# Splitting each weight tile on GpSimd in two whole instructions instead of eight quarters

## The diff under test

`split` on POOL works on whole tiles. Before, the rounding is four instructions of 256 columns and the remainder another four; after, each is one instruction of 1024 columns. The counter `w_hi_done` rises once for each tile instead of four times, and the wait on it is scaled to that. What is computed, the buffers, the order, and the two semaphores that PE waits for are the same; before as after, `ready` rises after the last column of `w_lo`.

```
-                    quarters = [slice(q * DM // 4, (q + 1) * DM // 4) for q in range(4)]
-                    for q in quarters:
-                        nc.gpsimd.tensor_scalar(w_hi[s][:, q], w_raw[s][:, q], 1.0, 0.0, ALU.mult, ALU.add).then_inc(w_hi_done, 1)
-                    pool.wait_ge(w_hi_done, p * 8 + 4 * (s + 1))
-                    for q in quarters:
-                        last = nc.gpsimd.tensor_tensor(w_lo[s][:, q], w_raw[s][:, q], w_hi[s][:, q].bitcast(F32), ALU.subtract)
-                    last.then_inc(ready, 1)
+                    nc.gpsimd.tensor_scalar(w_hi[s][:, :], w_raw[s][:, :], 1.0, 0.0, ALU.mult, ALU.add).then_inc(w_hi_done, 1)
+                    pool.wait_ge(w_hi_done, p * 2 + (s + 1))
+                    nc.gpsimd.tensor_tensor(w_lo[s][:, :], w_raw[s][:, :], w_hi[s][:, :].bitcast(F32), ALU.subtract).then_inc(ready, 1)
```

## What the kernel has to compute

```
xn = rmsnorm(x, g_mix)
u_lru, y_lru, q, k, v, gates = jnp.split(xn @ w_in, IN_SPLITS, axis=-1)
xc, lru_conv_new = causal_dwconv(u_lru, lru_conv_prev, w_lconv, b_lconv)
h, lru_h_new = rg_lru(xc, lru_h_prev, w_a, b_a, w_i, b_i, lam)
br_lru = (h * jax.nn.gelu(y_lru)) @ w_br_lru
...
br_attn = attn_fn(q, k, v, sink) @ w_br_attn
...
x = x + (g[:, :, 0] * br_lru + g[:, :, 1] * br_attn) @ w_out
gate_pre, up = jnp.split(rmsnorm(x, g_ffn) @ w_up, [D_FF], axis=-1)
gc, ffn_conv_new = causal_dwconv(gate_pre, ffn_conv_prev, w_fconv, b_fconv)
x = x + (jax.nn.gelu(gc) * up) @ w_down
```

## Baseline

| | us |
|---|---|
| median of three runs | 1885.27 |
| lowest and highest run | 1883.43 and 1885.86 |
| the profiled execution | 1883.43 |
| its span, first to last instruction | 1881.2 |
| PE busy in the span | 1820.4 |
| POOL busy in the span | 710.1 |
| DVE busy in the span | 659.4 |
| mean granted clock of TensorE | 0.982 of 2.4 GHz |

### One profiled run, no edit

How to read it: one execution, slowest core, us unless ns; L and a number is a source line. 1 busy time by engine, 2 the same in 40 slices (tenths; PEclk the granted TensorE clock), 3 DMA queues, 4 the chain that set the end, 5 groups by cost and what they waited for, 6 DMA issues and landing times.

```text
span 1881.2 us, 30692 instructions
## 1 busy us (share of the span) xinstructions
PE 1820.4 (97%) x11240; PEld 1769.3 (94%) x11240; DVE 659.4 (35%) x1391; ACT 582.6 (31%) x1152; POOL 710.1 (38%) x1160
## 2 busy tenths in 40 slices
PE   4999999999999998999999899999999999999999
PEld 4898888899999898999999899999999999999999
DVE  6504757711145655211435422211222211222211
ACT  4324544400147566111212433300333300333300
POOL 4422111133343443333444544433444433444432
PEclk8999989999999999999998999999999999999999
DMA  3111000011111111111311111111111111111113
GB/s 128 35 34 38 27 24 23 23 48 45 45 48 39 36 39 37 46 45 45 138 45 34 34 45 45 45 45 45 45 45 45 45 45 45 45 48 49 48 45 116
DMA packets 28516, 89.24 MB, mean 47 GB/s; under 512 B 3472, under 2 KB 8496, under 8 KB 28464
## 3 DMA queue, kind: packets, MB, share of 16 engines
q1 hardware_dynamic: 25488, 82.78, 13.7%
q10 hardware_dynamic: 2976, 5.72, 0.9%
HBM read 83.74 MB, written 4.75 MB: 47 GB/s over the span
## 4 chain that ended last, share of the span: by engine, by line
PE 85%; DVE 5%; ACT 4%; issue 3%; POOL 1%; ACTq 0%; DMA 0%; DVEq 0%; POOLq 0%; SPq 0%
PE banks L417 76%; DVE XC L1252 2%; PE banks L547 2%; PE banks L562 2%; PE banks L536 1%; PE banks L503 1%; PE banks L513 1%; PE banks L665 1%; ACT x_hi L756 1%; PE banks L666 1%; POOL x_lo L391 1%; DVE d_lo L1285 1%; DVE FA L1280 1%; DVE FI L1271 0%; ACT FS L934 0%
## 5 line engine op out<-in xcount | busy, mean ns | idle before, releaser
L417 PE MATMUL banks<-x_hi,w_hi 128*128 128x354 f32 (+1 forms) x2352 | 783.7, 333 | 20.1 <-POOL x_lo L391 13.5
L417 PE MATMUL banks<-x_lo,w_hi 128*128 128x354 f32 (+1 forms) x2352 | 772.7, 329 | 0.0
L417 PE MATMUL banks<-x_hi,w_lo 128*128 128x354 f32 (+1 forms) x2352 | 767.9, 326 | 0.0
L378 POOL TENSOR_SCALAR w_hi<-w_raw 128x256 fp32r<-128x256 f32 x560 | 260.9, 493 | 1112.8 <-DMA w_raw<-W 1112.8
L417 PEld LDWEIGHTS banks<-x_hi,w_hi 128*128 128x128 f32 x2352 | 451.1, 192 | 26.2 <-issue 21.1
L417 PEld LDWEIGHTS banks<-x_lo,w_hi 128*128 128x128 f32 x2352 | 451.0, 192 | 3.6 <-issue 1.0
L417 PEld LDWEIGHTS banks<-x_hi,w_lo 128*128 128x128 f32 x2352 | 450.4, 192 | 0.0
L381 POOL TENSOR_TENSOR w_lo<-w_raw,w_hi 128x256 fp32r<-128x256 f32 x560 | 411.4, 766 | 11.7
L417 PE MATMUL banks<-act_hi,w_lo 128*128 128x354 f32 (+1 forms) x576 | 186.8, 324 | 0.0
L417 PE MATMUL banks<-act_lo,w_hi 128*128 128x354 f32 (+1 forms) x576 | 186.7, 324 | 0.0
L417 PE MATMUL banks<-act_hi,w_hi 128*128 128x354 f32 (+1 forms) x576 | 186.4, 324 | 0.0
(11 more groups left out here) (173 smaller groups left out, 1753.1 us busy)
## 6 DMA issues: line engine op xcount, KB each, us to landing
w_raw<-W SPq DMA_DIRECT2D x140, 512.0 KB, 3.4
sqsum<-xT ACTq DMA_DIRECT2D x2, 2120.0 KB, 10.3
o_yT<-resid SPq DMA_DIRECT2D x8, 530.0 KB, 4.9
resid<-xT SPq DMA_DIRECT2D x4, 708.0 KB, 6.7
resid<-xT SPq DMA_DIRECT2D x2, 704.0 KB, 11.1
wabs<-wab ACTq DMA_DIRECT2D x8, 128.0 KB, 2.0
mat<-mats SPq DMA_DIRECT2D x1, 192.0 KB, 5.7
vec<-vecs SPq DMA_DIRECT2D x1, 143.0 KB, 5.6
```

The source lines that it names most:

```text
L378: nc.gpsimd.tensor_scalar(w_hi[s][:, q], w_raw[s][:, q], 1.0, 0.0, ALU.mult, ALU.add).then_inc(w_hi_done, 1)
L417: last = nc.tensor.matmul(out[:, 0:cn], w[s][:, k * P:(k + 1) * P], x[:, k, cc:cc + cn], start=(k == 0 and j == 0), stop=(k == KT - 1 and ...
```

## On the chip

Change in run time: +1.6%.

The changed kernel takes 1911.21 us (median of four runs, 1907.34 to 1916.63) against 1884.35 for the kernel before beside it (four runs, 1874.27 to 1885.86). The ratio is 1.0162, interval 1.0129 to 1.0194: slower by 1.6%. Its profiled execution took 1910.38 us, with a span of 1908.5.

What follows compares the result with a forecast made beforehand. PE was taken as the bound, with LRU-loop turns a ring through PE, ACT and DVE, which POOL holds up. Terms -1.6 + 17.5 + 2.7 + 1.8 + 1.3 + 0.7 + 1.0 = +23.4 gave 1907 us, range 1886 to 1926.

Steps and rivals of the forecast that it cites:

- What PE waits for: y tile of pair 0 and start of the FFN: each split 0.8 us shorter, -1.6 us in all.
- The first split of a turn: LRU loop: whole rounding and remainder hold DVE's short scan and first product, so the three subtractions start 0.6 us later.
- The second split of a turn: LRU loop, at the eighth and ninth taps: 2.5 us a turn, +17.5 us over seven turns.
- the rounding alone hits: LRU loop: only the rounding precedes the ninth tap, 1.4 us a turn; as a rival 1898 us, 20%.
- both hit: LRU loop: rounding holds the eighth tap (+0.8), remainder the ninth (+2.2); 3.6 us a turn.
- a switch: LRU loop: lateness of DVE, 0.64 us, at which the rounding comes ahead of the eighth tap; 0.6 was expected.
- both hit in every turn: Rival, LRU loop: rounding and remainder each hold a tap, 25 us and clock 5: 1917 us (1927 at upper bounds), 20%.
- The clock in the loop: LRU loop: longer PE waits bring two more turns at 1.2 GHz, +2.7 us, bounds 0 and +5.4.
- The start, `w_out`, the second norm, attention: DVE steps held by whole instructions: start +1.8, ahead of `w_out` +1.3, second norm +0.7, attention +1.0 us (bounds 0 and 5).
- The FFN: DVE and POOL mostly idle and banks freed a tile ahead, so 0; without that cover up to 2.2 us per up pair.
- The hold doesn't grow: Rival: POOL gives the port back between pieces, three PE waits shrink by 0.8 us each: 1881 us, no change, 15%.
- The remainder is much cheaper: Rival: whole remainder at its lower bound of 1.39 us, so the loop turns get shorter: 1878 us, 5%.

Runs made afterwards that it cites:

- the halves: Both the rounding and the remainder in two instructions of 512 columns for every tile, against the kernel before: 1887.0 us, ratio 1.0038.
- the run with six increments: Changed kernel, with POOL passing six semaphore increments ahead of the x tile's rounding in each loop turn but the last: 1895.4 us, ratio 1.0083 to the kernel before.
- the kernel that waits a turn too long: Changed kernel, but the x tile's split in the LRU loop waits for the ninth tap of the following turn: 2011.2 us, ratio 1.0688 to the kernel before.

## Review

### Why the prediction came out as it did

1907 was forecast, 1911.2 measured, slower as said. The mechanism is the one that was described, but that the sum came out so close is partly luck, since two misses cancel: the loop cost 9.6 us more than its terms, and the rest of the kernel 5.7 less.

**What PE waits for.** -1.6 forecast, -1.9 measured. Here is a split with DVE quiet, beside the earlier trace rows, and below it the start of the kernel, beside the earlier trace rows, both after:

```profile
1073.49 1.05 POOL L376 TENSOR_SCALAR w_hi<-w_raw 128x1024 fp32r<-128x1024 f32 x1
1074.62 2.37 POOL L378 TENSOR_TENSOR w_lo<-w_raw,w_hi 128x1024 fp32r<-128x1024 f32 x1
...
8.76 3.28 DVE L1086 TENSOR_TENSOR merged<-merged 128x1416 f32<-128x1416 f32 x2 [7.39 <-ACT merged L759]
12.07 2.55 DVE L1088 TENSOR_TENSOR nacc<-merged 128x354 f32<-128x354 f32 x1
...
19.05 2.56 DVE L1086 TENSOR_TENSOR merged<-merged 128x1416 f32<-128x1416 f32 x2 [0.97 <-ACT merged L759]
...
1037.52 2.51 DVE L1333 TENSOR_TENSOR nacc<-nacc,merged 128x354 f32<-128x354 f32 x1 [0.65 <-ACT merged L986]
...
948.15 0.44 PE L413 MATMUL banks<-x_hi,w_hi 128*128 128x354 f32 x1 [2.21 <-DVE x_lo L1312]
```

The split takes 3.50 us (3.55 forecast), the remainder 2.37 (2.4), the rounding 1.05 (1.07).

"GPSIMD Engine Reference" of the Trainium skill, "Elementwise — side-by-side cycle accounting", has 4497 ns for 2048 columns of two inputs, so an estimate of 2.25 for half; the trace's 2.37 to 2.50 is a little above it.

**The first split of a turn.** +0.6 forecast; L1281 is 0.67 later. L1270 at 0.98 us (1.2 forecast) and one L1276 at 2.33 (2.5) are the holds.

The rule of "SBUF — State Buffer", "Who interferes with whom", that the two engines exclude each other for a whole instruction, agrees with these rows, and with the halves and quarters between.

**The second split of a turn: the term that was mis-sized.** I took 2.5 us a turn, the middle between "the rounding alone hits" (1.4) and "both hit" (3.6), with a switch at 0.64 us of lateness and 0.6 on my account. The lateness was 0.67, and both hit in every turn: eighth tap 0.7 to 0.8 longer than a free one of 0.59, ninth tap 2.0 longer, as +0.8 and +2.2 had it. The ninth tap ends 3.25 later, which is 22.8 us for seven turns in place of 17.5. The other case exists and was sized rightly: in the run with six increments the ninth tap ends 1.2 later, where 1.4 had been worked out.

What failed is the step that weighed the two cases by the phase of a single turn. The 0.64 is the distance from the eighth tap to the second split in the turn of the earlier trace rows. Over the seven turns of the same trace that distance runs from 0.53 to 0.73 us and is 0.65 or less in five, and the holds in other runs show that a tap can lose even when its record starts up to 0.04 us ahead. So with 0.67 most turns had to go over to "both hit". After, the rounding starts 0.01 to 0.18 us ahead of the eighth tap, in all seven. Turns of both kinds, which the middle stood for, do occur: in the kernel with the rounding whole alone, whose eighth tap comes 0.6 later, the rounding holds the eighth tap in six turns and only the ninth in one. For the loop, the rival "both hit in every turn" (25 and a clock of 5) was right. A smaller misreading belongs here: before, the second split isn't quite too late to hurt, since the ninth tap takes 0.69 to 0.80 us in five of the seven turns, a free one 0.59.

**The clock in the loop.** +2.7 forecast, about 7 measured, as what is left of the loop (29.8 less 22.8). In the loop the granted clock stood at 1.2 GHz for 37.5 us, for 13.7 before. The waits of 4.5 us came in every turn. Each of the two figures is that of one execution.

**The start, `w_out`, the second norm, attention.** DVE's L1088 is done at 14.62 (14.6 forecast) and the start's chain is 1.8 us later, as forecast; then another L1086 waits 0.97 for ACT, and PE's first tile comes 2.75 later than before, of which 0.7 is left where PE waits for the first split (56.10 against 55.38). Ahead of `w_out` PE resumes 0.9 sooner (a wait of 2.21, 3.12 before) and then waits 2.18 at the next tile: +1.3, as forecast. L1333 takes 2.51 (0.53 before) and PE has a new wait of 1.4 us behind it (+0.7 forecast). Attention is 0.8 longer (1.0 forecast).

**The FFN and what wasn't forecast.** Windows of before, first the start and the LRU loop, then the FFN (stretch, its us, busy us of PE, PEld, DVE, ACT, POOL, granted clock, DMA share, GB/s):

```profile
2.00:148.00 146.00, 119.32 (x703) 115.88 (x704) 56.68 (x90) 47.22 (x82) 59.79 (x88) 0.92 0.20 67
...
529.00:747.00 218.00, 203.19 (x1128) 190.03 (x1127) 126.06 (x213) 137.35 (x228) 89.10 (x120) 0.97 0.13 40
...
1048.00:1881.00 833.00, 829.20 (x5112) 828.90 (x5112) 202.73 (x430) 205.91 (x332) 329.69 (x561) 1.00 0.15 49
```

and of after:

```profile
2.00:148.00 146.00, 117.00 (x738) 114.48 (x738) 60.06 (x91) 48.58 (x86) 52.61 (x36) 0.96 0.20 67
...
526.00:773.60 247.60, 211.42 (x1126) 194.29 (x1126) 146.49 (x213) 136.94 (x228) 62.79 (x30) 0.92 0.12 36
...
1077.00:1908.00 831.00, 827.68 (x5112) 827.39 (x5112) 262.37 (x432) 206.77 (x332) 250.69 (x140) 1.00 0.16 50
```

In the FFN DVE is busy for 60 us more and PE's time doesn't grow: 0, as forecast; the reason given there wasn't tested. PE is even busy for 1.5 us less; before, it had a stretch at the lower clock near 1049 us. In the first 148 us PE does 35 matmuls more in the same stretch, at a granted clock of 0.96 in place of 0.92, although its first tile comes later: before, PE ran at 1.2 GHz from 141 to 148 us, after it didn't. That is a gain of some 3 us in a stage in which nothing had been forecast. The change doesn't decide it. The kernel with six increments splits up to the loop exactly as the changed kernel does, and it has the stretch; these are the windows of the changed kernel and of that one:

```profile
141.00:148.00 7.00, 7.00 (x62) 7.00 (x61) 0.51 (x1) 1.36 (x4) 3.46 (x2) 1.00 0.27 77
...
141.00:148.00 7.00, 7.00 (x43) 7.00 (x43) 0.00 (x0) 0.00 (x0) 0.00 (x0) 0.65 0.11 28
```

In the same way it is absent with the second split behind the ninth tap and present in the kernel that waits a turn too long, which also differ in the loop alone. What brings it on stays open, and these 3 us are not an effect of whole tiles. With them the part outside the loop comes to -2.5 (27.3 of span less 29.8 of loop) where +3.2 was forecast; they are more than half of that miss.

**The range and the rivals.** 1886 to 1926 held it. "The hold doesn't grow" fell with the first L1276 of 2.33 us. "The remainder is much cheaper" fell with 2.37 against 1.39. "The rounding alone hits" fell by an order of arrival that was 0.01 to 0.18 us apart.

### What to carry to other kernels

When two engines shut each other out for whole instructions, merging instructions on the one off the critical path lengthens single waits on the other: look at where each arrives in the other's queue before counting saved instructions. The better length depends on where the instruction falls: long where PE waits for it, short beside a chain that a ring of engines runs through. Where the estimated phase lies close to a switch between two cases, read it in every turn of the trace and not in one, and give each case its full time and its own chance. And where a few us are compared between two profiles, look first at how long each of them was at the lower clock.

### What was not expected of the hardware

- An order of arrival decides 2 us a turn, with starts that lie 0.01 to 0.18 us apart. With whole tiles it came out the same way in all seven turns, with the rounding whole alone in six of seven. A tap was held even where the rounding's record begins 0.01 to 0.04 us behind it.
- Shorter is better beside DVE, although POOL takes longer: the first rounding of a turn takes 4.71 us in eighths, 3.25 in quarters and 2.34 to 2.68 whole, and the ninth tap ends 12.75, 13.1 and 16.35 us after the scan's start (with quarters, the remainder is in eighths). Three products behind eighths of a rounding take 1.64 us, free ones 1.40.
- A stretch at the lower clock, worth some 3 us, is there or not 400 us ahead of the loop, in kernels whose code is the same up to that point.
